# A hybrid scan, attention and MLP layer on eight cores: powers of the scan on VectorE, U's first two tiles together, four output tiles to a PSUM bank, and no root in two operands

## The chip, the cores and the metric

One Trainium2 chip, the same program on 8 cores. The metric is the device time of the slowest core in microseconds (us), the median of several executions. Engines are named as in the rows: PE is TensorE (PEld its weight loads), DVE is VectorE, ACT is ScalarE, POOL is GpSimd, SP starts most DMAs.

## The reference

One layer for 512 prompt tokens and 64 sample tokens, width 1024, everything in float32:

```python
h = rmsnorm(x, lp['norm_mix_pre'])
z = h @ lp['w_in']
u, q, k, v, g_s, g_a = jnp.split(z, [OFF_Q, OFF_K, OFF_V, OFF_GS, OFF_GA], axis=-1)
y_ssm, h_re, h_im = ssm_prompt(u32, disc, lp['ssm_c_re'], lp['ssm_c_im'])      # s[t] = a * s[t-1] + B u[t], complex, 64 x 64 states
att, win_k, win_v = swa_prompt(q, k, v, lp['attn_sinks'])                      # window of 128
y_ssm = jax.nn.gelu(y_ssm + lp['ssm_d'].astype(jnp.float32) * u32)
y_ssm = (y_ssm * jax.nn.sigmoid(y_ssm @ lp['w_glu'])).astype(x.dtype)
mixed = jax.nn.sigmoid(g_s) * (y_ssm @ lp['p_ssm']) + jax.nn.sigmoid(g_a) * (att @ lp['p_att'])
x = x + rmsnorm(mixed @ lp['w_out'], lp['norm_mix_post'])
h = rmsnorm(x, lp['norm_x_pre'])
x = x + rmsnorm(cross_attention(h, mem_kv[0], mem_kv[1], lp['w_xq'], lp['w_xo']), lp['norm_x_post'])
h = rmsnorm(x, lp['norm_ff_pre'])
x = x + rmsnorm(jnp.square(jax.nn.relu(h @ lp['w_ff1'])) @ lp['w_ff2'], lp['norm_ff_post'])
```

`rmsnorm(x, g)` is x / sqrt(mean(x^2) + eps) * g; `cross_attention` multiplies h by w_xq, attends to 256 memory rows and multiplies by w_xo.

## The kernel before

**Tiling.** Each core owns 72 tokens (a chunk of 64 of the prompt and 8 of the sample) and computes all features of them. Tokens lie along the free dimension, features on partitions. Float32 products are made of half-precision parts: a number is split in a high part (bf16 or f16) and a low part (the rest), and a product is high*high + high*low + low*high, with a fourth term where the call of `tiles` says True.

**Slabs.** All weights come as 164 slabs of 128 x 1024 float32 (512 KB), in a fixed order (ORDER): U (8), V (2), K (2), Q (8), GS (8), GA (8), PATT (8), GLU (8), PSSM (8), OUT (8), MK (8), XQ (8), MV (8), XO (8), FF1 (32), FF2 (32). SP loads them into a ring of 12 buffers that grows to 34. The high part of a slab is the upper half of its bits; the low part is one subtraction, `raw` from `raw`, made by DVE (L799) or by POOL (L406), by the table ON_POOL. TensorE needs it before the slab's matmuls (`slab_ready`). Each engine runs its instructions in written order; `lows(until)` is written between other work of DVE and makes the lows whose turn has come.

**First half.** PE makes U for five token tiles: own (72 tokens), E0, MIX, E1, E2 (`u_tile`). Each needs the gain and the high part by ACT (`gain`) and the low part by DVE (`norm_low`). The rows' roots (`row_norm`: ACT squares 1024 columns and takes a root) come from a second copy of the tokens, loaded by rows on ACT's own queue (`load_rows`), one after the other. While MIX is made, PE also turns B (`turn_bbar`), turns the own U (`turn_own`) and makes B u (`bu`, 16 groups, each copied by ACT to own_s). POOL makes `powers`, a^1 to a^128 for 32 pairs of states, by doubling, with w = 1, 2, ... 64 (L435 to L438). DVE makes own_n (the normed own tokens, L930), oL (its low part, L936), and the scan: nine blocks of eight tokens, `local(1)` to `local(7)` inside all blocks at once (L902, L904, L906), then `carried` from block to block (L912 to L920). V and K follow U on PE, then Q, the scores, GS and GA, and the state passing between chunks (the m-rounds: PE L1403, DVE L995).

**Output tiles.** PE puts each 128 x 72 product in a PSUM bank of its own (three banks in turn, `bank(n)`), and ACT or DVE reads it with one instruction per tile (`tile_out`, `attended`, `gate`, `hidden_low`).

**Second half.** `sub_layer(n, post, pre)` on DVE and ACT closes each of the three sub-layers: root of the output's mean square, gain, residual, then the next norm: xq = x_own * gain (L1146), its total, a reciprocal (L1152), xq times root (L1154), the high part xH on ACT and the low part xL on DVE (L1157); the operands of XQ and of FF1. FF1 is followed per tile by ACT relu (L617) and Square, DVE f (L1192) and fL (L1185).

Of the kernel before, what the change touches and what calls it, by code (L numbers as in the profile page):

```python
# [20 lines left out]
F16 = mybir.dt.float16  # L21
BF16 = mybir.dt.bfloat16
# [53 lines left out]
TILE_LIST = [(name, j) for name, j in SLAB_LIST if name not in ("U", "V", "MV") and (name != "FF2" or j < 8)]  # L76
TILE = {key: n for n, key in enumerate(TILE_LIST)}
TILE_ENGINE = ["dve" if name in ("K", "PATT", "PSSM") else "act" for name, _ in TILE_LIST]
# [18 lines left out]
PATT_FIRST = 4  # L97
GATES_FIRST, GATES_LAST = 2, 14
RELUS = 6
FIRST, LAST = slice(0, 6), slice(6, 8)  # L100
# [33 lines left out]
def build(nc, a):  # L134
    ctx = ExitStack()
    with ctx:
# [36 lines left out]
        x_stage = [x0, x1_]  # L173
        B0 = o
# [57 lines left out]
        fH, fL, f0, f1, *relu, tsum, _ = row(B0, ("fH", [P, FF // P, OWN], BF16), ("fL", [P, FF // P, OWN], F16), ("f0", [P, OWN]), ("f1", [P, OWN]),  # L232
                                          *[(f"relu{i}", [P, OWN]) for i in range(RELUS)], ("tsum", [P, 2, OWN]))

# [13 lines left out]
        f = [f0, f1]  # L248
        ps = ctx.enter_context(nc.psum_tensor("ps", [P, 8, 512], F32))

        def sem(name):
# [3 lines left out]
        x_loaded = [sem(f"x_loaded{i}") for i in range(5)]  # L255
        mem_loaded = [sem(f"mem_loaded{i}") for i in range(2)]
        (vecs_loaded, ident_loaded, small_loaded, bc_loaded, xres_loaded, bias_loaded, sinks_loaded, cache_loaded, pick_loaded, smk_loaded,
         smv_loaded, stored) = map(sem, (
             "vecs_loaded", "ident_loaded", "small_loaded", "bc_loaded", "xres_loaded", "bias_loaded", "sinks_loaded", "cache_loaded",
# [34 lines left out]
        def bank(n, cols=OWN):  # L294
            return ps[:, n % 3, 0:cols]
# [104 lines left out]
        def _(pool):  # L400
# [1315 lines left out]
```

## Time and profile before

| | us |
|---|---|
| median of 3 runs | 512.59 (512.3 to 513.73) |
| the profiled execution | 515.34, its span 513.2 (core 7, the slowest; the other cores from 496.7) |
| busy in the span | PE 376.5 (73%), DVE 371.8 (72%), ACT 149.6 (29%), POOL 299.0 (58%) |
| first half | U's tiles 12.8 to 96.4, V and K 101.4 to 117.3, Q to 153.5, scores and m-rounds to 225.6, y to 267.9 |
| second half | GLU 272.8, OUT from 312.4, MK from 329.1, XQ to 359.0, XO to 407.0, FF1 from 422.8, FF2 to 506.4 |

The profile is of one execution; its span leaves out 2.1 us around it. The slabs' lows take DVE 128.7 us (92 of them) and POOL 188.9 us (72).

### The profile page before, as it was taken

To read this page: it belongs to the slowest core of one execution; us is meant where nothing else is said; L and a number is where in the kernel's file an instruction comes from. 1 tells how busy PE (TensorE), PEld (TensorE's weight loads), DVE (VectorE), ACT (ScalarE), POOL (GpSimd) and SP (SyncE) were. 2 spreads that over 40 slices of the span, in tenths; PEclk is the share of its full clock that TensorE was granted. 3 is DMA by queue.
4 is the path that set the end of the run, shared out by engine and by line. 5 is a ranking of instruction groups with operands and counts; after the bars stand their busy time and mean duration, and the time that the engine had idled before them with its cause. 6 is when DMAs were issued, how large, how long until landed. Compare 5 with 4: busy or idle time off the path is not lost.

```text
span 513.2 us, 12605 instructions; the slowest of 8 cores (496.7 to 513.2 us)
## 1 busy us (share of the span) xinstructions
PE 376.5 (73%) x5458; PEld 297.8 (58%) x5458; DVE 371.8 (72%) x537; ACT 149.6 (29%) x411; POOL 299.0 (58%) x172
## 2 busy tenths in 40 slices
PE   0798899691255975699998747599997619656995
PEld 0344554271254653466997746499447619656995
DVE  4591527399955599888828698969761798999972
ACT  5748564310012623141204221123202314331000
POOL 5799959999637105908241565443295353435980
PEclk9989799987559679695899788899998858896898
DMA  8993005932237245120559999994997998998000
GB/s 223 334 308 91 0 1 147 292 133 82 83 90 239 85 125 163 42 83 0 152 222 274 321 338 335 336 344 139 324 342 274 318 352 269 327 338 330 3 5 24
DMA packets 29402, 101.18 MB, mean 197 GB/s; under 512 B 4572, under 2 KB 5468, under 8 KB 28836
## 3 DMA queue, kind: packets, MB, share of 16 engines
q1 hardware_dynamic: 28544, 97.47, 57.9%
q10 hardware_dynamic: 804, 2.92, 1.9%
q8 instruction: 43, 0.70, 0.6%
q14 instruction: 11, 0.09, 0.1%
HBM read 97.12 MB, written 3.25 MB: 196 GB/s over the span
## 4 chain that ended last, share of the span: by engine, by line
PE 52%; DVE 28%; issue 7%; DMA 6%; ACT 5%; SPq 1%; DVEq 0%; ACTq 0%
PE ps L1217 26%; PE ps L1262 5%; DVE raw L799 5%; PE ps L1539 4%; DMA raw<-in_slabs 3%; DMA rows<-in_x_rows 3%; PE ps L1466 2%; DVE pp L902 2%; PE ps L1403 2%; DVE mem_x L809 2%; PE ps L1305 2%; PE ps L1552 2%; DVE own_s L904 2%; DVE pp L915 1%; DVE pp L912 1%
## 5 line engine op out<-in xcount | busy, mean ns | idle before, releaser
L406 POOL TENSOR_TENSOR raw<-raw 128x1024 f16<-128x1024 f32 x72 | 188.9, 2638 | 141.2 <-DMA raw<-in_slabs 141.2
L799 DVE TENSOR_TENSOR raw<-raw 128x1024 f16<-128x1024 f32 x92 | 128.7, 1457 | 5.5 <-DMA raw<-in_slabs 5.4
L1262 PE MATMUL ps<-raw,hH 128*128 128x512 f16 (+3 forms) x160 | 55.3, 414 | 16.1 <-DVE raw L799 16.1
L1217 PE MATMUL ps<-oH,raw 128*128 128x72 f16 x384 | 28.6, 223 | 26.0 <-DVE raw L799 26.0
L1217 PE MATMUL ps<-xH,raw 128*128 128x72 f16 x640 | 36.6, 208 | 11.5 <-issue 5.8
L1217 PEld LDWEIGHTS ps<-oH,raw 128*128 128x128 bf16 (+1 forms) x384 | 26.4, 117 | 28.0 <-issue 27.3
L1217 PEld LDWEIGHTS ps<-xH,raw 128*128 128x128 bf16 (+1 forms) x640 | 35.9, 106 | 11.2 <-DVE xL L1157 6.1
L1217 PE MATMUL ps<-fH,raw 128*128 128x72 bf16 x512 | 37.9, 206 | 4.6 <-DVE fL L1185 3.1
L1217 PEld LDWEIGHTS ps<-fH,raw 128*128 128x128 bf16 (+1 forms) x512 | 37.4, 105 | 4.9 <-DVE fL L1185 3.2
L1217 PE MATMUL ps<-xL,raw 128*128 128x72 f16 x320 | 36.3, 208 | 5.1 <-issue 5.1
L1262 PEld LDWEIGHTS ps<-raw,hH 128*128 128x128 f16 (+1 forms) x160 | 16.9, 106 | 38.4 <-issue 16.6
L1217 PE MATMUL ps<-fL,raw 128*128 128x72 f16 x512 | 37.9, 206 | 0.0
L1217 PEld LDWEIGHTS ps<-fL,raw 128*128 128x128 bf16 (+1 forms) x512 | 37.5, 105 | 0.0
L1217 PEld LDWEIGHTS ps<-xL,raw 128*128 128x128 bf16 x320 | 33.4, 106 | 6.3 <-issue 6.3
L1262 PE MATMUL ps<-raw,hL 128*128 128x512 bf16 (+1 forms) x80 | 33.1, 414 | 0.0
L1403 PE MATMUL ps<-u_tok,turned 128*64 128x80 f32 x256 | 19.5, 282 | 15.4 <-DVE mb L995 14.0
L1217 PE MATMUL ps<-oL,raw 128*128 128x72 f16 x192 | 27.2, 223 | 0.0
L902 DVE TENSOR_TENSOR pp<-a_step,own_s 128x1152 f32<-128x1152 f32 x7 | 16.3, 2323 | 15.0 <-ACT own_s L487 14.9
L1403 PEld LDWEIGHTS ps<-u_tok,turned 128*64 128x64 f32 x256 | 13.6, 164 | 22.7 <-issue 20.1
L1217 PE MATMUL ps<-mmH,raw 128*128 128x256 f16 x128 | 23.0, 284 | 5.0 <-DVE raw L799 5.0
L436 POOL TENSOR_TENSOR p_tmp<-powers,a_pow 128x1024 f32<-128x1024 f32 (+4 forms) x11 | 24.4, 2216 | 0.0
L435 POOL TENSOR_TENSOR powers<-powers,a_pow 128x1024 f32<-128x1024 f32 (+4 forms) x11 | 19.6, 1778 | 7.9 <-DVE disc L864 7.2
(299 smaller groups left out, 1007.9 us busy)
## 6 DMA issues: line engine op xcount, KB each, us to landing
raw<-in_slabs SPq DMA_DIRECT2D x164, 512.0 KB, 10.6
rows<-in_x_rows ACTq DMA_DIRECT2D x5, 512.0 KB
x_stage<-in_x_tiles SPq DMA_DIRECT2D x4, 512.0 KB, 11.1
mem_x<-in_mem_tiles SPq DMA_DIRECT2D x2, 512.0 KB, 6.7
smk<-in_mem_k SPq DMA_DIRECT2D x1, 1024.0 KB, 13.1
smv<-in_mem_v SPq DMA_DIRECT2D x1, 1024.0 KB, 16.1
out_mem_k_new<-mkT SPq DMA_DIRECT2D x1, 1024.0 KB, 4.5
out_mem_v_new<-mv SPq DMA_DIRECT2D x1, 1024.0 KB, 5.5
```

The source lines that it names most:

```text
L406: g.tensor_tensor(low(t), raw[SLOT[t]][:], high(t), ALU.subtract).then_inc(low_pool, 1)
L435: g.tensor_tensor(powers[:, :, r, w:2 * w], powers[:, :, r, 0:w], cr, ALU.mult)
L436: seq(g.tensor_tensor(t_, powers[:, :, r, 0:w], ci, ALU.mult))
L799: v.tensor_tensor(low(t), raw[SLOT[t]][:], high(t), ALU.subtract).then_inc(low_dve, 1)
L809: last = v.scalar_tensor_tensor(x[:, k, 0:c], x[:, k, 0:c], vecs[:, gain, k:k + 1], rroot[:, 0:c], ALU.mult, ALU.mult)
L902: seq(v.tensor_tensor(pp[:], a_step[:].rearrange("p i c r -> p i (c r)").unsqueeze(2).broadcast_to(wide), by_block[:, :, j - 1].unsqueeze( ...
L904: seq(v.tensor_tensor(by_block[:, :, j], by_block[:, :, j], pp[:, 0], ALU.add))
L1217: last = mm(out, w[:, c], x[:, k0 + k], start=(start and k == 0 and p == 0), stop=(stop and k == KT - 1 and p == len(parts) - 1))
L1262: last = mm(out[:, half], x[:, k], w[:, c], start=(k == 0 and p == 0), stop=(k == KT - 1 and p == 2))
L1305: last = mm(ps[:, 6 + x % 2, c * 2 * OWN:(c + 1) * 2 * OWN], b_turn[:, m, c], uT_pad[:, m, j:j + 2, :].rearrange("p j t -> p (j t)"), star ...
L1403: last = mm(ps[64 * gi:64 * gi + 64, 6 + r // 2 % 2, o_:o_ + SLOTS * 16], turned[r % 3][:, c, 64 * gi:64 * gi + 64], u_tok[:, :, ch], star ...
L1539: last = mm(ps[:, 2 * m + half, :], x[:, k, m * P:(m + 1) * P], w[:, c], start=(k == 0 and p == 0), stop=(k == KT - 1 and p == 2))
```

## The change

It has four parts.

1. **Powers on VectorE.** The doubling leaves POOL and becomes `double(w)` on DVE, written between DVE's other work: w = 1, 2, 4 after bbar, 8 after MIX's low, 16 after the root of MIX, 32 after E1's low, 64 after own_n. own_n, double(64), oL and the lows of V and K now stand ahead of all seven local steps. a_sub (three copies out of powers) is made by DVE after the keys' banks.
2. **U own and E0 together.** PE takes the two tiles by slab in turn. x_own is loaded once and the gain reads it. The loads by rows go from ACT's queue to SP's (`by_rows`), with two buffers. The products turn_bbar, turn_own and bu are spread over MIX's slabs in another way, and ACT's gains and row norms stand in another order.
3. **Four output tiles per PSUM bank** (all but K and MK), and one ACT or DVE instruction for the four (288 columns instead of 72). GA's sigmoid is applied as the bank is read. FF1's relu and root are one DVE operation from PSUM (`hidden`); ACT squares in place and copies the high part.
4. **No root in XQ's and FF1's operands.** xq, xH and xL are made from x_own * gain; the second total of the sub-layer comes after XQ's (FF1's) third slab, and the root is applied where the bank is read.

```diff
+GROUP = {name: 1 if name in ("K", "MK") else 4 for name, _, _ in ORDER}
-TILE_ENGINE = ["dve" if name in ("K", "PATT", "PSSM") else "act" for name, _ in TILE_LIST]
+TILE_ENGINE = ["dve" if name in ("K", "PATT", "PSSM", "XQ", "FF1") else "act" for name, _ in TILE_LIST]
...
+            def by_rows(i):
+                if i >= 2:
+                    sp.wait_ge(row_root_ready, i - 1)
+                sp.dma_start(row_stage[i % 2][0:ROWS[i]], a["x_rows"][i, 0:ROWS[i]]).then_inc(rows_loaded[i % 2], 16)
...
-            def load_rows(i):
-                act.dma_start(rows[0:ROWS[i]], a["x_rows"][i, 0:ROWS[i]]).then_inc(rows_loaded, 16)
...
+            def double(w):
+
+                some = min(PAIRS, 512 // w)
+                for r0 in range(0, PAIRS, some):
+                    r = slice(r0, r0 + some)
+                    sh = [P, 2, some, w]
+                    cr, ci = (a_pow[:, c, r].unsqueeze(1).unsqueeze(3).broadcast_to(sh) for c in range(2))
+                    t_ = p_tmp[:, :, 0:some * w].rearrange("p c (r n) -> p c r n", n=w)
+                    v.tensor_tensor(powers[:, :, r, w:2 * w], powers[:, :, r, 0:w], cr, ALU.mult)
+                    seq(v.tensor_tensor(t_, powers[:, :, r, 0:w], ci, ALU.mult))
+                    v.tensor_tensor(powers[:, 0, r, w:2 * w], powers[:, 0, r, w:2 * w], t_[:, 1], ALU.subtract)
+                    seq(v.tensor_tensor(powers[:, 1, r, w:2 * w], powers[:, 1, r, w:2 * w], t_[:, 0], ALU.add))
...
             norm_low(MIX_T)
+            double(8)
             row_root_inverse(MIX_T)
+            double(16)
             norm_low(E1_T)
-
-
+            double(32)
+            norm_low(E2_T)
+            for i in (E1_T, E2_T, KV_ROWS):
+                row_root_inverse(i)
+            dve.wait_ge(rr_b_ready, 2)
+            dve.wait_ge(on_ready, 1)
+            v.tensor_tensor(own_n[:], own_n[:], rr_b[:, COL0[OWN_T]:COL0[OWN_T] + OWN].unsqueeze(1).broadcast_to([P, KT, OWN]),
+                            ALU.mult).then_inc(on_ready, 1)
+            double(64)
+            dve.wait_ge(o_ready, 1)
+            dve.wait_ge(on_ready, 2)
+            v.tensor_tensor(oL[:], own_n[:], oH[:], ALU.subtract).then_inc(o_ready, 1)
             lows(SLAB["Q", 0])
...
+            for j in range(1, SUB - 1):
+                seq(local(j))
             last = local(SUB - 1)
...
                 for i, k in enumerate((LOWER, UPPER)):
                     dve.wait_ge(sub_ready, 2 * n + i + 1)
-                    v.tensor_tensor(xq[:, k], x_own[:, k], by_feature(pre, k), ALU.mult)
+                    v.tensor_tensor(xq[:, k], x_own[:, k], by_feature(pre, k), ALU.mult).then_inc(hf_ready, 1)
+                for i, k in enumerate((LOWER, UPPER)):
+                    dve.wait_ge(hh_ready, 2 * n + i + 1)
+                    dve.wait_ge(hf_ready, 2 * n + i + 1)
+                    v.tensor_tensor(xL[:, k], xq[:, k], xH[:, k], ALU.subtract).then_inc(hl_ready, 1)
+                lows(fill[1])
...
-                for k in (LOWER, UPPER):
-                    v.tensor_tensor(xq[:, k], xq[:, k], by_token(k), ALU.mult).then_inc(hf_ready, 1)
...
+            def hidden(g):
+                dve.wait_ge(slab_done, SLAB["FF1", 4 * g + 3] + 1)
+                if g >= RELUS:
+                    dve.wait_ge(fl_ready, g + 1 - RELUS)
+                v.scalar_tensor_tensor(f[g % RELUS][:], bank(TILE["FF1", g]), 0.0, by_token(four(g)), ALU.max,
+                                       ALU.mult).then_inc(dve_emptied, 1)
...
-            u_tile(OWN_T)
+            for n, ks in ((OWN_T, [0, 1, 2]), (E0_T, [0]), (OWN_T, [3]), (E0_T, [1]), (OWN_T, [4]), (E0_T, [2]), (OWN_T, [5]), (E0_T, [3, 4]),
+                          (OWN_T, [6]), (E0_T, [5]), (OWN_T, [7]), (E0_T, [6, 7])):
+                u_tile(n, ks=ks)
...
             total(2)
+            tiles("FF1", 0, 3, xH, xL, False, ready=(hl_ready, 4))
             total(3)
-            tiles("FF1", 0, 32, xH, xL, False, ready=(hl_ready, 4))
+            tiles("FF1", 3, 32, xH, xL, False)
```

DVE before, from the lows of V and K on (L799) through the first local steps (L902 to L906), with E2's low (L824), the roots' reciprocals (L815) and own_n (L930):

```order
L799 TENSOR_TENSOR raw<-raw 128x1024 [waits w_loaded11]
L902 TENSOR_TENSOR pp<-a_step,own_s 128x1152 [waits bu_cp]
L904 TENSOR_TENSOR own_s<-own_s,pp 128x9x64 [waits dve_seq]
L906 TENSOR_TENSOR own_s<-own_s,pp 128x9x64 [waits dve_seq]
L824 TENSOR_TENSOR hL<-x_stage,hH 128x8x128 [waits h_high,dve_seq]
```

The lows of V and K come first and the steps begin as soon as B u is copied; the waits for the roots stand between them.

DVE in the change, from E2's low (L773) and the roots (L764) through own_n (L875), the first of the four rounds of double(64) (L830 to L833), and what follows them:

```order
L773 TENSOR_TENSOR hL<-x_stage,hH 128x8x128 [waits h_high,dve_seq]
L764 RECIPROCAL rr<-row_root 128x1 [waits row_root_ready] x3
L875 TENSOR_TENSOR own_n<-own_n,rr_b 128x576 [waits on_ready,rr_b_ready]
L830 TENSOR_TENSOR powers<-powers,a_pow 128x2x8x64
L831 TENSOR_TENSOR p_tmp<-powers,a_pow 128x1024
L832 TENSOR_TENSOR powers<-powers,p_tmp 128x8x64 [waits dve_seq]
L833 TENSOR_TENSOR powers<-powers,p_tmp 128x8x64
```

```order
L880 TENSOR_TENSOR oL<-own_n,oH 128x576 [waits on_ready,o_ready]
L748 TENSOR_TENSOR raw<-raw 128x1024 [waits w_loaded8]
L748 TENSOR_TENSOR raw<-raw 128x1024 [waits w_loaded9]
L748 TENSOR_TENSOR raw<-raw 128x1024 [waits w_loaded10]
L748 TENSOR_TENSOR raw<-raw 128x1024 [waits w_loaded11]
L889 TENSOR_TENSOR pp<-a_step,own_s 128x1152 [waits bu_cp]
```

The lows of V and K (L748) and the first local step (L889) now stand behind own_n and the doubling, that is behind the last of the roots.

## Rows read from the trace of the kernel before

**Rows 1.** Stretches: length, busy PE, PEld, DVE, ACT, POOL; PEclk, DMA share, GB/s.
```profile
117.40:133.80 16.40, 0.00 (x0) 0.01 (x1) 16.23 (x9) 0.00 (x0) 16.40 (x7) 0.60 0.12 36
133.80:154.00 20.20, 10.18 (x192) 9.93 (x192) 14.21 (x32) 2.04 (x9) 7.30 (x4) 0.56 0.37 110
...
465.00:506.40 41.40, 36.83 (x1009) 36.46 (x1007) 32.31 (x33) 2.19 (x8) 28.29 (x4) 0.87 0.19 73
```

**Rows 2.** DVE timeline, ops that ended long idle times: start, us, [idle before <- releaser].
```profile
50.08 2.26 DVE L824 TENSOR_TENSOR hL<-x_stage,hH 128x1024 f16<-128x1024 f32 x1 [8.68 <-ACT hH L487]
...
73.93 1.36 DVE L902 TENSOR_TENSOR pp<-a_step,own_s 128x1152 f32<-128x1152 f32 x1 [14.94 <-ACT own_s L487]
...
98.04 0.16 DVE L815 RECIPROCAL rr<-row_root 128x1 f32<-128x1 f32 x1 [8.85 <-ACT row_root L498]
```

**Rows 3.** Chain of waits, the end of VectorE's block and Q on PE: start, us, what.
```profile
144.92 1.30 DVE raw L799
146.36 7.15 PE ps L1217 x144
```

**Rows 4.** DVE timeline: four lows, two local steps, the keys' bank.
```profile
52.26 6.73 DVE L799 TENSOR_TENSOR raw<-raw 128x1024 f16<-128x1024 f32 x4
...
111.64 1.36 DVE L902 TENSOR_TENSOR pp<-a_step,own_s 128x1152 f32<-128x1152 f32 x1
...
113.03 0.76 DVE L904 TENSOR_TENSOR own_s<-own_s,pp 128x576 f32<-128x576 f32 x1
...
115.30 3.05 DVE L902 TENSOR_TENSOR pp<-a_step,own_s 128x1152 f32<-128x1152 f32 x1
...
118.38 2.33 DVE L904 TENSOR_TENSOR own_s<-own_s,pp 128x576 f32<-128x576 f32 x1
...
130.69 0.42 DVE L942 TENSOR_TENSOR kT<-ps,rr_b 128x264 f32<-128x264 f32 x1
```

**Rows 5.** POOL timeline: one operation of the powers, and lows of slabs.
```profile
54.18 5.91 POOL L437 TENSOR_TENSOR powers<-powers,p_tmp 128x512 f32<-128x512 f32 x1
...
114.64 13.15 POOL L406 TENSOR_TENSOR raw<-raw 128x1024 f16<-128x1024 f32 x5
...
124.79 10.60 POOL L406 TENSOR_TENSOR raw<-raw 128x1024 f16<-128x1024 f32 x4
...
139.39 1.90 POOL L406 TENSOR_TENSOR raw<-raw 128x1024 f16<-128x1024 f32 x1 [4.00 <-DMA raw<-in_slabs]
```

**Rows 6.** Chain of waits in FF1 and FF2.
```profile
436.07 2.56 issue
438.63 5.55 PE ps L1217 x125
...
472.25 1.21 DVE raw L799
473.60 32.84 PE ps L1217 x928
```

**Rows 7.** ACT timeline (ACTq: its DMA queue) between U's tiles and own_n.
```profile
49.95 1.10 ACT L534 ACTIVATE u_tok<-ps,rr 128x1024 f32<-128x1024 f32 x1
...
76.12 1.06 ACT L487 ACTIVATE hH<-x_stage 128x1024 f16<-128x1024 f32 x1
...
88.30 0.35 ACTq L490 DMA_DIRECT2D rows<-in_x_rows  x1
...
96.54 1.06 ACT L495 ACTIVATE rows<-rows 128x1024 f32<-128x1024 f32 x1 [7.54 <-DMA rows<-in_x_rows]
...
98.32 1.81 ACT L607 ACTIVATE own_n<-x_own,vecs 128x72 f32<-128x72 f32 x7
```

**Rows 8.** DVE timeline: the last operations ahead of FF1.
```profile
415.22 1.18 DVE L1117 TENSOR_REDUCE tsum<-sq 128x72 f32<-128x288 f32 x2
...
420.19 2.52 DVE L1157 TENSOR_TENSOR xL<-xq,xH 128x288 f16<-128x288 f32 x2
```

**Rows 9.** Groups by line: DVE's operation f in FF1 (busy, mean ns, idle before).
```profile
L1192 DVE TENSOR_TENSOR f<-relu 128x72 f32<-128x72 f32 x32 | 17.0, 532 | 5.1 <-ACT relu L617 2.0
```

More of the change, by code:

```diff
@@ L570, in _ @@
                 copy(b_turn[:, 2 * r:2 * r + 2].rearrange("p m c q -> p (m c q)"), ps[:, 5 + r % 2, :]).then_inc(bt_cp, 1)
-            def own_turned(half):
+            act.wait_ge(tabs_clear, 2)
+            for half in range(2):
                 act.wait_ge(ut_ps, half + 1)
@@ L579, in own_turned @@
                 copy(uT[:, m], src).then_inc(ut_cp, 1)
-            act.wait_ge(tabs_clear, 2)
-            own_turned(0)
-            gain(E1_T)
-            u_out(E0_T)
-            own_turned(1)
+                if half == 0:
+                    row_norm(MIX_T)
             def bu_out(x):
@@ L673, in _ @@
             last.then_inc(atth_ready, 1)
-            for i in range(GATES_LAST, len(GATES)):
-                gate_out(i)
-            act.wait_ge(*emptied(TILE["GA", 7]))
-            s_.activation(ga[:], ga[:], ACT.Sigmoid).then_inc(gates_ready, 1)
+            tile_out(("GA", 1), ga[:, four(1)], ACT.Sigmoid)
             act.wait_ge(yd_ready, 1)
@@ L777, in _ @@
             sub_layer(1, "XO", False)
-            for j in range(32):
-                if j >= RELUS:
-                    act.wait_ge(f_ready, j + 1 - RELUS)
-                tile_out(("FF1", j), relu[j % RELUS][:], ACT.Relu)
-                act.wait_ge(*emptied(TILE["FF1", j]))
-                s_.activation(fH[:, j], relu[j % RELUS][:], ACT.Square).then_inc(fh_ready, 1)
+            for g in range(8):
+                act.wait_ge(*emptied(TILE["FF1", g]))
+                seq(s_.activation(f[g % RELUS][:], f[g % RELUS][:], ACT.Square))
+                copy(fH[:, four(g)], f[g % RELUS][:]).then_inc(fh_ready, 1)
             sub_layer(2, "FF2", True)
@@ L943, in _ @@
                 lows(SLAB["Q", 1 + j])
+            for part, c in ((0, 0), (1, 1)):
+                v.tensor_copy(a_sub[:, :, part], powers[:, c, :, 1:SUB + 1].rearrange("p r t -> p t r"))
+            seq(v.tensor_scalar(a_sub[:, :, 2], powers[:, 1, :, 1:SUB + 1].rearrange("p r t -> p t r"), -1.0, None, ALU.mult))
             dve.wait_ge(smp_done, 1)
-            dve.wait_ge(sub_powers, 1)
             for b in range(1, BLOCKS - 1):
@@ L1206, in slab_ready, with tile @@
                 pe.wait_ge(low_pool if ON_POOL[t] else low_dve, LOW_COUNT[t])
-            def tile(n, t, xh, xl, four, cols=OWN, k0=0, start=True, stop=True):
+            def tile(out, t, xh, xl, four, k0=0, start=True, stop=True):
                 slab_ready(t)
                 hi, lo = high(t), low(t)
-                out = bank(n, cols)
                 for k in range(KT):
@@ L1486, in _ @@
             squares(1, msq, P)
[L1487 removed]
+            tiles("OUT", 0, 8, mixH, mixL, True, ready=(mixl_ready, 2))
             def total(n):
```

454 lines of the change are left out of this document (197 added, 257 removed).

## The prediction

> **What bounds the kernel now.** I read the table of stretches first. Its columns are start and end, length, then busy time of the five engines. Between 117.4 and 133.8 us TensorE does nothing while VectorE is busy 16.23 us of 16.40, and it is idle for half of the next 20 us [rows 1]. The VectorE timeline says why. VectorE idled 8.68, 14.94 and 8.85 us before 98 us [rows 2], and then has a solid block. It holds the local steps of the scan (L902, L904, L906), the keys' bank (L942) and the low halves of the Q slabs (L799), and TensorE can go on only when the last of these, Q2's, is through. The chain of waits goes the same way: a VectorE low at 144.92, then TensorE from 146.36 [rows 3]. So the end of the first half hangs on when VectorE's block starts and how much is in it.
>
> In the block a local step costs 1.36 + 0.76 + 0.76 us plus gaps, 2.97 in all, where GpSimd is quiet, and 3.05 and 2.33 for a short one where GpSimd makes lows [rows 4]. Between 115.3 and 130.7 two steps that would take 5.94 us took 15.4, and beside them GpSimd made 6.2 lows (five in 13.15 us, four in 10.60; alone one takes 1.90) [rows 5]. So each GpSimd low costs VectorE (15.4 - 5.94) / 6.2 = 1.53 us.
>
> Late in the kernel, FF1's tiles are paced by TensorE's own gaps: runs of about 125 matmuls, and 2.56 us of "issue" before one of 5.55, a little less at the others, some 7.1 us per run on the mean; after 473.6 us, 928 matmuls take 32.84 us, 0.0354 us each [rows 6].
>
> **Part 1, the start of VectorE's block.** In the change's excerpt the three waits on the rows' roots stand before own_n in one place, no longer between local steps. ACT is what own_n waits for: before, it waited 7.54 us for the last of its own loads of rows [rows 7]. These loads move to SP with two buffers, so only the last one, for keys and values, is exposed. U and E0 interleaved by slab bring the products forward, and a gain, its high half and a u_out are no longer ahead of ACT's copies of the turned U. They are worth 2.2 (76.12 less the 73.9 at which the copies ended), 1.06 and 1.10 [rows 7], together 4.3: the last of ACT's sixteen B.u copies, which released VectorE at 73.93 [rows 2], comes at 69.6. Then ACT does two u_outs (2.2), the diagonals (three small ones, 0.8), the gain of E2 (2.4) with its high half (1.06), and the square and root of E1 (1.5), all by [rows 7]: 77.6. The last load of rows may go only then. Before, it took 8.2 us from its issue at 88.30 to its use at 96.54, while slabs shared the DMA engines [rows 7]. Now the Q slabs queue behind it on SP, so I take 4.8, with 2 and 8 as ends. From the square to the end of own_n's gain on ACT it is 3.7 us (96.54 to 100.2) [rows 7]. That gives **86.1 us** for VectorE's own_n, where the block began at 98.04 [rows 2]: **-11.9 us**, between -14.7 and -8.7.
>
> **Part 2, what is in the block.** The powers up to 32 stand in time in which VectorE idled (32 us by [rows 2]). An operation with 576 elements takes 0.76, one with 1152 takes 1.36 [rows 4], so one with 512 some 0.7 and one with 1024 some 1.25. double(1) to double(32) are at most 21 us by these, and their cover holds. The last, double(64), does not lie there: it follows own_n and precedes oL and the lows of V and K. It has four rounds of two 1024-element and two 512-element operations: 4 x (1.30 + 1.30 + 0.73 + 0.75) = **16.3 us**. GpSimd, free of powers, makes four lows of Q beside it, and GS0 to GS3 beside the local steps: 8 x 1.53 = **12.2 us**. The block is then own_n 0.8, double(64) 16.3, oL 0.8, four lows 5.1, seven steps 7 x 2.97 = 20.8, and 12.2: 55.9 us. It ends at 142.0, where the keys' bank was read at 130.69 before [rows 4]: **+11.3 us**. What is queued behind double(64): TensorE finishes E2 at about 91.5 and waits for V0's low until 111.
>
> From the keys' bank to the end of Q2's low it was 15.5 us (130.69 to 146.2). Three operations for a_sub come in (+1.0), and the carried steps and the lows between them lose their neighbours on GpSimd, which has run out of landed slabs (-3.5): 13.0. Q2's low ends at 155.0 for 146.2: **+8.8 us**. Scores, softmax and carries follow as before.
>
> The rule that speaks hardest here is in the Trainium skill, "SBUF — State Buffer", section "Who interferes with whom": an operation of VectorE with two inputs in SBUF contends with GpSimd's reads and the loser blocks outright. Taken as the whole 1.90 of a low, the sum would be 8 x 0.37 = 3 us worse; the rows show 1.53 of 1.90, and the sum goes by them.
>
> **Part 3, four tiles to a bank.** FF1's 32 operations f on 72 elements take 0.53 each, 17.0 in all [rows 9]; an operation with 576 takes 0.76 [rows 4], so eight with 288 take under 6. The saving lies where TensorE is the bound, so I count 0 for it. At the four places where the last tile's operation is awaited (GLU to PSSM, PSSM to OUT, XQ to scores, FF2 to the end) a larger one is exposed: +0.3 each at least; the lows of slabs that stood between the small ones come sooner or later by one. Up to OUT's start I take -1.6 (the patt, yg and mix operations are out of VectorE's way), at MK +1.3 (mem_root and mem_high moved), at the cross scores +1.3 (a new multiplication by the root, two lows behind it): **+1.0** together, -1 to +3.
>
> **Part 4, the root leaves XQ's and FF1's operands.** In the sub-layer before FF1 the second sum (tsum, 415.22), a low, a reciprocal and the product of xq and root stand between xq's first product and xL at 420.19 [rows 8]; they leave the path: **-4.9 us** at FF1's start. At XQ it is hidden behind MK's tiles and gives nothing. FF1 doesn't hand this on. TensorE is ahead by 4.9 - 1.0 = 3.9 us, or 3.9 / 7.1 x 125 = 69 matmuls, when the slabs stop coming (after 465 us the DMA engines work 0.19 of 41.4 us [rows 1], so at about 473), and from there those are worth 69 x 0.0354 = 2.4 us. So the +1.0 and the -4.9 together become -2.4, and the stop at 472.25 for a low [rows 6] goes with the grouping (-1.2). The tail has larger groups (+0.5). Parts 3 and 4: -2.4 - 1.2 + 0.5 = **-3.1 us**, between -6 and +1.
>
> On those gaps the Trainium skill, "Runtime: NRT & Kernel Launch", section "Instruction fetch mechanics", says that crossing a block of 256 instructions is mostly hidden. Were they hidden here, FF1's gain would stay whole and the time be 1.5 us lower; the gaps in [rows 6] come once in about 125 matmuls with their weight loads, so the trace disagrees and the sum goes by it.
>
> **The sum.** +8.8 - 3.1 = +5.7. The profiled execution took 515.34, 2.75 us above the median of 512.59, and I take the same distance: 512.6 + 5.7 = **518.3 us**. A measurement of this kernel can tell about 0.3% (1.5 us) from no change.
>
> **The rivals.**
> (a) *GpSimd does not get in between.* On VectorE back-to-back operations ran at 1.68 a low (6.73 for four) at 52.26, while GpSimd's L437 of 512 elements took 5.91 [rows 4, 5]: there VectorE kept the port and GpSimd starved. If double(64) and the steps run dense in the same way, the 12.2 us fall away, the block ends at 129.8, and the time is 518.3 - 12.2 = **506.1, faster**. It decides as soon as more than half of the eight lows cost nothing (below 512). Against it: the steps at 115.30 to 130 were dense too, and were slowed. Chance 0.22.
> (b) *Groups of four make TensorE wait in FF1.* Per group VectorE has 2.7 lows of 1.3, one f operation and one fL, some 5.2 alone and 6.0 beside GpSimd's; TensorE needs 5.55 for a run of 125 matmuls [rows 6]. f is needed four tiles late, and the bank before it is freed later. Then 8 x 0.5 us and the loss of the gain of part 4 come on top: **523**, slower. Chance 0.15.
> (c) *The rows land early.* The last load takes 2 us and ACT is through 1.3 us sooner than I have it; own_n starts at 82 and the sum becomes +1.6: **514.2**, at the edge of no change. Chance 0.15; if double(64)'s operations are shorter by a tenth too, it falls within 0.3%.
> The change says what it does; that it fails to is no rival here, since the excerpts show double(64) ahead of V's lows.
>
> **How the numbers follow.** The forecast has 0.48 (514.5 to 522), (a) 0.22, (b) 0.15, (c) 0.15. Faster: (a) and a part of (c), 0.27. Same: most of what lies between 511 and 514, 0.11. Slower: 0.62. The range must take in (a) and (b) for 8 in 10: 505.5 to 524.0; the forecast's own is 514.5 to 522.
>
> **What would show it.** own_n on VectorE near 86 us; four rounds of powers until about 109, with GpSimd's lows of Q inside, those VectorE operations at over 2 us; TensorE idle from 91.5 to 111, and again from 127 to 142; the keys' bank near 142, Q2's tile near 155; no reciprocal between xq and xL ahead of FF1; gaps of 2 to 3 us in FF1 as before. I am wrong if the powers' 1024-element operations stay at 1.3 beside GpSimd's lows, or if TensorE starts V before 105.

## The result: 1.0% slower

The changed kernel takes 518.1 us (median of 4 runs, 516.42 to 520.29), the kernel before 513.13 beside it; the ratio is 1.010, with a 95% interval from 1.006 to 1.014. The forecast was 518.3 us, 5.7 above the 512.6 of the kernel before; measured beside each other the two differ by 5.0. Some executions of any kernel here run slower, with a lower granted clock on some cores: the ratios and their intervals leave these out, the medians of the experiments below do not. The profiled execution of the changed kernel took 516.42 us, its span 514.6 (core 0, the slowest; the others from 504.4).

Its table of stretches has the first two of [rows 1] and one more ahead of them; the columns are those of [rows 1]:

```profile
101.40:117.40 16.00, 6.90 (x48) 5.02 (x48) 15.72 (x22) 0.00 (x0) 0.00 (x0) 0.61 0.03 4
117.40:133.80 16.40, 8.01 (x73) 6.73 (x72) 16.05 (x11) 0.84 (x2) 8.80 (x4) 0.81 0.37 126
133.80:154.00 20.20, 3.04 (x48) 2.90 (x48) 19.20 (x43) 0.00 (x0) 3.79 (x2) 0.50 0.17 53
```

TensorE is less than half busy in all three; in the first of them it was busy 15.88 us in the kernel before. VectorE is as busy as before in the first two (15.72 and 16.23 us then) and busier in the third (14.21 then). GpSimd, which has no powers to make any longer, works 0, 8.80 and 3.79 us in them, where it worked 15.75, 16.40 and 7.30. TensorE's timeline names the stops (start, us, operation, [idle before, releaser]):

```profile
110.50 0.37 PE L1322 MATMUL ps<-raw,hH 128*128 128x256 bf16 x1 [19.09 <-DVE raw L748]
...
142.72 0.22 PE L1198 MATMUL ps<-oH,raw 128*128 128x72 f16 x1 [17.30 <-DVE raw L748]
...
154.85 0.24 PE L1198 MATMUL ps<-oH,raw 128*128 128x72 f16 x1 [9.09 <-DVE raw L748]
```

V waits 19.09 us for its first low half, Q0 17.30 us, Q2 9.09 us, each time for VectorE. VectorE's timeline shows why, and answers to [rows 2, 4]:

```profile
85.78 0.76 DVE L875 TENSOR_TENSOR own_n<-own_n,rr_b 128x576 f32<-128x576 f32 x1 [2.28 <-ACT own_n L575]
86.45 1.22 DVE L830 TENSOR_TENSOR powers<-powers,a_pow 128x1024 f32<-128x1024 f32 x1
87.59 1.22 DVE L831 TENSOR_TENSOR p_tmp<-powers,a_pow 128x1024 f32<-128x1024 f32 x1
88.84 2.27 DVE L832 TENSOR_TENSOR powers<-powers,p_tmp 128x512 f32<-128x512 f32 x1
...
92.88 2.92 DVE L831 TENSOR_TENSOR p_tmp<-powers,a_pow 128x1024 f32<-128x1024 f32 x1
...
98.73 2.80 DVE L830 TENSOR_TENSOR powers<-powers,a_pow 128x1024 f32<-128x1024 f32 x1
...
101.45 1.21 DVE L831 TENSOR_TENSOR p_tmp<-powers,a_pow 128x1024 f32<-128x1024 f32 x1
...
109.06 4.97 DVE L748 TENSOR_TENSOR raw<-raw 128x1024 f16<-128x1024 f32 x4
113.91 1.36 DVE L889 TENSOR_TENSOR pp<-a_step,own_s 128x1152 f32<-128x1152 f32 x1
...
127.40 2.33 DVE L891 TENSOR_TENSOR own_s<-own_s,pp 128x576 f32<-128x576 f32 x1
...
140.95 0.42 DVE L915 TENSOR_TENSOR kT<-ps,rr_b 128x264 f32<-128x264 f32 x1
...
148.12 1.93 DVE L907 TENSOR_TENSOR own_s<-own_s,pp 128x64 f32<-128x64 f32 x1
...
153.50 3.80 DVE L748 TENSOR_TENSOR raw<-raw 128x1024 f16<-128x1024 f32 x3
```

own_n starts at 85.78 (98.04 was the start of the old block). double(64) runs from 86.45 to 107.75 with its operations at 1.22 and 0.69 us where GpSimd is quiet, and at 2.8 to 2.9 and 2.27 where it is not. The lows of V and K end at 114.0, the first local step starts at 113.91, and the keys' bank is read at 140.95. GpSimd's side, answering to [rows 5]:

```profile
88.11 2.45 POOL L420 TENSOR_TENSOR raw<-raw 128x1024 f16<-128x1024 f32 x1 [80.09 <-DMA raw<-in_slabs]
92.43 2.29 POOL L420 TENSOR_TENSOR raw<-raw 128x1024 f16<-128x1024 f32 x1 [1.87 <-DMA raw<-in_slabs]
...
119.70 1.90 POOL L420 TENSOR_TENSOR raw<-raw 128x1024 f16<-128x1024 f32 x1 [19.25 <-DMA raw<-in_slabs]
...
126.34 5.14 POOL L420 TENSOR_TENSOR raw<-raw 128x1024 f16<-128x1024 f32 x2 [0.98 <-DMA raw<-in_slabs]
```

The idle time of 80.09 us in the first row is what the powers have left behind on GpSimd.

One execution's slowest core is one of eight with spans up to 16 us apart, so the stages are compared by their means over the eight cores of the profiled executions, read from each core's timeline (us):

| moment | before | changed | difference | forecast |
|---|---|---|---|---|
| the keys' bank (VectorE) | 127.8 | 139.8 | +12.0 | +11.3 |
| end of Q2's low | 145.8 | 153.6 | +7.8 | +8.8 |
| end of the last mixL (OUT may start) | 307.4 | 312.1 | +4.6 | +7.2 |
| end of the last mmL (MK may start) | 320.1 | 328.8 | +8.7 | +8.5 |
| first exp of the cross scores (ACT) | 359.5 | 369.9 | +10.4 | +9.8 |
| end of xL ahead of FF1 | 415.5 | 420.7 | +5.2 | +4.9 |
| start of ACT's last square of FF2's output | 497.9 | 502.9 | +5.0 | +5.2 |
| end | 504.3 | 510.1 | +5.8 | +5.7 |

The forecast's column is the sum of its terms up to that moment.

### The profile page after: what moved, and what is told of

It reads as the page before. It is cut to its first block, busy times and chain, and to the rows that moved or that the text cites. A ratio compares the mean times of both kernels' runs of the same rounds, so it can differ in the third digit from the quotient of the medians.

```text
span 514.6 us, 12251 instructions; the slowest of 8 cores (504.4 to 514.6 us)
## 1 busy us (share of the span) xinstructions
PE 366.6 (71%) x5458; PEld 290.7 (56%) x5458; DVE 371.1 (72%) x535; ACT 129.5 (25%) x300; POOL 211.1 (41%) x88
## 4 chain that ended last, share of the span: by engine, by line
PE 46%; DVE 35%; ACT 7%; issue 7%; DMA 4%; SPq 1%; DVEq 0%; ACTq 0%
PE ps L1198 25%; DVE raw L748 7%; PE ps L1511 4%; DMA raw<-in_slabs 3%; PE ps L1443 2%; DVE pp L889 2%; PE ps L1380 2%; DVE mem_x L758 2%; PE ps L1524 2%; DVE own_s L893 2%; DVE own_s L905 2%; PE ps L1287 1%; DVE powers L830 1%; DVE p_tmp L831 1%; DVE own_s L891 1%
## 5 line engine op out<-in xcount | busy, mean ns | idle before, releaser
L420 POOL TENSOR_TENSOR raw<-raw 128x1024 f16<-128x1024 f32 x72 | 192.6, 2688 | 244.8 <-DMA raw<-in_slabs 244.7
L748 DVE TENSOR_TENSOR raw<-raw 128x1024 f16<-128x1024 f32 x92 | 133.2, 1512 | 4.0 <-DMA raw<-in_slabs 3.9
L1242 PE MATMUL ps<-raw,hH 128*128 128x512 bf16 (+3 forms) x160 | 53.1, 403 | 14.9 <-DVE raw L748 12.4
L1198 PEld LDWEIGHTS ps<-xH,raw 128*128 128x128 bf16 (+1 forms) x640 | 34.1, 103 | 20.7 <-issue 9.0
L1198 PE MATMUL ps<-fH,raw 128*128 128x72 bf16 x512 | 36.1, 203 | 4.9 <-issue 4.3
L1198 PEld LDWEIGHTS ps<-fL,raw 128*128 128x128 bf16 (+1 forms) x512 | 35.8, 103 | 4.5 <-issue 4.5
L1242 PEld LDWEIGHTS ps<-raw,hH 128*128 128x128 f16 (+1 forms) x160 | 16.6, 104 | 36.0 <-issue 15.4
L1198 PE MATMUL ps<-fL,raw 128*128 128x72 f16 x512 | 36.1, 203 | 0.0
L1322 PE MATMUL ps<-raw,hH 128*64 128x256 bf16 (+3 forms) x48 | 9.3, 307 | 19.1 <-DVE raw L748 19.1
L1198 PEld LDWEIGHTS ps<-oL,raw 128*128 128x128 bf16 x192 | 22.0, 116 | 0.0
L970 DVE TENSOR_TENSOR mb<-ps,bbar 128x320 f32<-128x320 f32 x32 | 14.2, 484 | 8.6 <-PE ps L1380 7.9
```

The lines of the kernel that those rows point to most:

```text
L420: g.tensor_tensor(low(t), raw[SLOT[t]][:], high(t), ALU.subtract).then_inc(low_pool, 1)
L748: v.tensor_tensor(low(t), raw[SLOT[t]][:], high(t), ALU.subtract).then_inc(low_dve, 1)
L970: last = v.tensor_tensor(mb[o2_ % 2][c][:], sums, b2, ALU.mult)
L1198: last = mm(out, w[:, c], x[:, k0 + k], start=(start and k == 0 and p == 0), stop=(stop and k == KT - 1 and p == len(parts) - 1))
L1242: last = mm(out[:, half], x[:, k], w[:, c], start=(k == 0 and p == 0), stop=(k == KT - 1 and p == 2))
```

## The experiments

Each kernel is the changed one with an edit, timed in five rounds beside the kernel before; a ratio is to the kernel before, with its interval. 0.001 is half a microsecond. The changed kernel, run again on another chip as a yardstick, had 1.0116 [1.0082, 1.0150], median 518.9.

> The changed kernel as it is, as the yardstick for the three kernels beside it. Every theory expects 1.010 of the kernel before, between 1.006 and 1.014.

### double(64) ahead of own_n

```diff
             norm_low(MIX_T)
             double(8)
+            double(16)
             row_root_inverse(MIX_T)
-            double(16)
+            double(32)
             norm_low(E1_T)
-            double(32)
+            double(64)
             norm_low(E2_T)
...
-            double(64)
             dve.wait_ge(o_ready, 1)
```

> The changed kernel with double(16), (32) and (64) each written one place earlier, so that double(64) stands before E2's low instead of behind own_n. Theory A (VectorE's block is the bound and double(64) is 14.9 us of it, GpSimd's four lows of Q cost the same wherever VectorE is dense): own_n stays near 85.8 us, V0's low ends near 93 instead of 110, the keys' bank is read 15 us earlier than in the changed kernel (126 instead of 141 on the slowest core), and all of it arrives at the end: 518.1 - 14.9 = 503.2 us, between 501 and 506. Rival B (behind the block something else takes over, such as K's tiles on TensorE or the slabs' DMAs): the keys' bank comes earlier but the time falls by less than 7 us, above 511. Rival C (GpSimd's four lows found VectorE only because of double(64)): the bank comes 21 us earlier and the time is 497.

Measured: 501.87 us, ratio 0.983 [0.981, 0.986], so 14 to 15 us less than the changed kernel (1.010 to 1.012). On the mean over cores V0's low ends at 88.7 instead of 109.1, the keys' bank is read at 125.6 instead of 139.8 (-14.2), and all later stages are 14 to 16 us earlier. Its VectorE timeline:

```profile
88.30 0.76 DVE L876 TENSOR_TENSOR own_n<-own_n,rr_b 128x576 f32<-128x576 f32 x1 [2.28 <-ACT own_n L575]
...
90.48 5.12 DVE L748 TENSOR_TENSOR raw<-raw 128x1024 f16<-128x1024 f32 x4
95.48 1.36 DVE L889 TENSOR_TENSOR pp<-a_step,own_s 128x1152 f32<-128x1152 f32 x1
96.87 2.33 DVE L891 TENSOR_TENSOR own_s<-own_s,pp 128x576 f32<-128x576 f32 x1
...
101.61 2.93 DVE L889 TENSOR_TENSOR pp<-a_step,own_s 128x1152 f32<-128x1152 f32 x1
...
128.80 0.42 DVE L915 TENSOR_TENSOR kT<-ps,rr_b 128x264 f32<-128x264 f32 x1
```

own_n is followed by oL and the lows at once. The local steps take longer than in the changed kernel (2.93, 2.33 and 2.33 us for the second one), since the eight lows of GpSimd, made one behind the other, now fall on them:

```profile
92.61 23.75 POOL L420 TENSOR_TENSOR raw<-raw 128x1024 f16<-128x1024 f32 x8 [84.59 <-DMA raw<-in_slabs]
```

Theory A holds. The 14.9 us of double(64) were the whole of it, GpSimd's four lows cost the same in another place, and nothing behind took over as the bound.

### V's and K's lows ahead of own_n

```diff
-            for i in (E1_T, E2_T, KV_ROWS):
+            for i in (E1_T, E2_T):
                 row_root_inverse(i)
+            lows(SLAB["Q", 0])
+            row_root_inverse(KV_ROWS)
...
-            lows(SLAB["Q", 0])
             by_block = own_s[:].rearrange("p (b j) c r -> p b j (c r)", j=SUB)
```

> The changed kernel with the four lows of V and K ahead of the last root (keys and values) and own_n, in VectorE's idle time from 79 to 83 us. Theory A (VectorE's block is the bound): its length falls by 5.0 us, own_n comes up to 0.8 us later, TensorE starts V at 92 instead of 111 and that by itself gives nothing: 518.1 - 4.5 = 513.6 us, between 512 and 515. Rival B (what costs is TensorE's stop before V): the start of V 19 us earlier gives more than 10 us, below 508. Rival C (V and K done earlier free their slabs, and GpSimd's lows of GS0 to GS3 fall into double(64) as well): the block is no longer than now and the gain the same as in A, since eight lows cost 12.5 us in either place.

Measured: 513.21 us, ratio 1.006 [1.003, 1.010]. The keys' bank comes 3.7 us earlier on the mean (136.1), the end 4.1 us; by the ratios it is 2 to 3 us. TensorE had V's first low 29 us earlier (80.1 for 109.1), and that gave nothing by itself. Rival B falls; A's 4.5 is nearly reached by the cores' means and not by the ratios. GpSimd's eight lows all fell on double(64) here, as rival C had it, and cost VectorE 13 us as in the changed kernel.

### GpSimd waits for the last local step

```diff
+            pool.wait_ge(smp_done, 1)
             while todo[0] < SLAB["GA", 5]:
                 lows(todo.pop(0))
```

> The changed kernel with one wait more: GpSimd makes its first low (Q1's) only when VectorE's last local step is through. Theory A (each GpSimd low costs VectorE about 1.56 us while both read SBUF): double(64) takes 14.9 instead of 21.2 us, the seven steps 20.8 instead of 27.0, and the keys' bank is read 12.5 us earlier, at 128.5 on the slowest core. The eight lows, 15 us of GpSimd's time, then run beside the carried steps and slow those; part of the 12.5 is given back: 510 us, between 506 and 515. Rival B (the slow operations have another cause, such as the DMAs of the slabs): the bank stays near 141, GpSimd's lows come 30 us late, and the time is 520 or more.

Measured: 517.59 us, ratio 1.010 [1.006, 1.013]: no change. (In the profiled execution, which took 513.85, the cores end 3.1 us earlier on the mean than in that of the changed kernel; the ratio does not bear it out.) The timelines show a gain, and its loss:

```profile
87.69 1.22 DVE L831 TENSOR_TENSOR powers<-powers,a_pow 128x1024 f32<-128x1024 f32 x1
88.83 1.22 DVE L832 TENSOR_TENSOR p_tmp<-powers,a_pow 128x1024 f32<-128x1024 f32 x1
...
103.21 0.75 DVE L881 TENSOR_TENSOR oL<-own_n,oH 128x576 f16<-128x576 f32 x1
...
108.72 1.34 DVE L890 TENSOR_TENSOR pp<-a_step,own_s 128x1152 f32<-128x1152 f32 x1
...
129.43 0.42 DVE L916 TENSOR_TENSOR kT<-ps,rr_b 128x264 f32<-128x264 f32 x1
...
132.54 0.41 DVE L916 TENSOR_TENSOR kT<-ps,rr_b 128x264 f32<-128x264 f32 x1
132.87 3.76 DVE L919 COPY a_sub<-powers 128x256 f32<-128x256 f32 x2
...
138.68 1.81 DVE L900 TENSOR_TENSOR pp<-a_sub,own_s 128x64 f32<-128x64 f32 x1
...
147.81 1.93 DVE L903 TENSOR_TENSOR pp<-a_sub,own_s 128x64 f32<-128x64 f32 x1
```

```profile
129.60 20.06 POOL L420 TENSOR_TENSOR raw<-raw 128x1024 f16<-128x1024 f32 x10 [121.58 <-DVE own_s L894]
```

double(64) runs undisturbed: its sixteen large operations take 14.9 us, from 87.69 to 102.5, the steps at 2.98 us each, and the keys' bank is read at 127.4 on the mean, 12.3 us earlier than in the changed kernel (12.5 expected). Then GpSimd makes ten lows from 129.60 to 149.66, and beside them a_sub's three operations and the first carried steps take 1.7 to 2.1 us each, which take 0.22 to 0.38 alone. Q2's low ends at 154.2 on the mean, for 153.6. So theory A's cost per low holds within 0.2 us, but my estimate of the total (510) was wrong: an operation is held up by about 1.6 us per low of GpSimd however small it is, so that postponed lows cost on small operations what they had cost on large ones.

### The root of the second memory tile

```diff
                 if g == 0:
                     mem_high(0)
                     mem_squares(1)
+                    mem_root(1)
...
-                    if n == 0 and g == 1:
-                        mem_root(1)
```

This came out of the profile of the changed kernel, where mmL, the low half of the memory tokens that MK needs, ended 4.0 us later behind mixL than before (MK's first product stood 18.8 us behind OUT's first, for 15.4). ACT takes that root behind the first four tiles of OUT, where it had been behind the first two; VectorE and then TensorE wait:

```profile
322.41 0.95 DVE L756 RECIPROCAL rroot<-root 128x128 f32<-128x128 f32 x1 [4.62 <-ACT root L657]
...
330.18 1.22 DVE L1064 TENSOR_TENSOR mmL<-mem_x,mmH 128x1024 f16<-128x1024 f32 x1 [1.12 <-ACT mmH L463]
```

```profile
332.75 0.37 PE L1198 MATMUL ps<-mmH,raw 128*128 128x256 f16 x1 [5.67 <-DVE raw L748]
```

> The changed kernel with ACT's root of the second memory tile taken ahead of mixH's second half instead of behind the first four tiles of OUT. In the changed kernel VectorE idled 4.62 us for that root and TensorE 5.67 us ahead of MK. Theory A (this wait is on the path): MK starts 4 to 4.6 us earlier, and the time falls by 4 us, between 3 and 5. Rival B (MK's start is not what the cross scores wait for; the first sub-layer's total and roots are): the gain is under 1.5 us.

Measured: 514.85 us, ratio 1.006 [1.003, 1.008], beside 1.012 of the changed kernel: 3 us, the lower end of A. ACT's root is taken at 315.69 and VectorE no longer waits for it; what is left is

```profile
321.93 0.93 DVE L755 RECIPROCAL rroot<-root 128x128 f32<-128x128 f32 x1
322.90 5.26 DVE L757 SCALAR_TENSOR_TENSOR mem_x<-mem_x,vecs,rroot 128x128 f32<-128x128 f32 x8
333.20 1.23 DVE L1063 TENSOR_TENSOR mmL<-mem_x,mmH 128x1024 f16<-128x1024 f32 x1 [5.03 <-ACT mmH L463]
```

5.03 us for mmH, the high half, which ACT now makes only behind OUT's last tiles. On the mean over cores mmL ends 14.9 us behind mixL, for 16.7 in the changed kernel and 12.7 before, and MK's first product stands 16.4 us behind OUT's first: 2.5 us earlier, where theory A had 4 to 4.6.

### The root back in FF1's operands

```diff
+                if n == 1:
...
+                    dve.wait_ge(total_root, 2 * n + 2)
+                    seq(v.reciprocal(rroot[:, 0:OWN], root[:, 0:OWN]))
+                    for k in (LOWER, UPPER):
+                        v.tensor_tensor(xq[:, k], xq[:, k], by_token(k), ALU.mult).then_inc(hf_ready, 1)
...
-            tiles("FF1", 0, 3, xH, xL, False, ready=(hl_ready, 4))
             total(3)
-            tiles("FF1", 3, 32, xH, xL, False)
+            tiles("FF1", 0, 32, xH, xL, False, ready=(hl_ready, 4))
```

> The changed kernel with the root back in FF1's operands (second total, reciprocal and the product of xq and root ahead of xH and xL, the multiplication at the output by ones instead, so that the instruction is the same). XQ stays as changed. Theory A (FF1 is paced by TensorE's gaps while slabs come, so a later start is partly made up): xL of FF1 is ready 5 us later, the last VectorE low half of f about 3 us later, the end 2.4 us later: 520.5 us, between 519.5 and 522. Rival B (nothing is made up): the whole 5 us arrive: 523.1. Rival C (FF1 is bound by the slabs' arrival): the end does not move, 518.1.

Measured: 521.6 us, ratio 1.019 [1.015, 1.023], on a chip where the changed kernel had not run; the cores' mean end was only 1.0 us later than the changed kernel's. That could be A or B, so it was run again beside it.

> The kernel with the root back in FF1's operands once more, now beside the changed kernel on one chip, since the first run gave a ratio to before of 1.019 +-0.004, which is 4.6 us more than the changed kernel's 1.010 had been, while the mean end of its eight cores was only 1.0 us later. Theory A (a part is made up in FF1 and FF2): 2.4 us more than the changed kernel beside it, between 1 and 3.5. Theory B (nothing is made up): 5 us more, between 4 and 6.

Measured: 521.38 us, ratio 1.016 [1.012, 1.019], the changed kernel beside it 1.012: 2.3 us. From ACT's square of XO's last tiles to the end of xL it is 14.1 us on the mean over cores instead of 8.9, which is 5.2 us more; the last fL is 4.5 us later by the same measure and the end 3.1. So about half of what FF1's start gains is given back by the end: A fits best, but the two intervals overlap and do not shut out B or C.

### One FF1 tile per bank and instruction

```diff
-GROUP = {name: 1 if name in ("K", "MK") else 4 for name, _, _ in ORDER}
+GROUP = {name: 1 if name in ("K", "MK", "FF1") else 4 for name, _, _ in ORDER}
...
+                v.scalar_tensor_tensor(f[j // 4 % 2][:, j % 4], bank(TILE["FF1", j])[:, j % 4], 0.0, rroot[:, 0:OWN], ALU.max,
+                                       ALU.mult).then_inc(dve_emptied, 1)
```

> The changed kernel with one PSUM bank, one VectorE and two ACT instructions per FF1 tile again instead of per four tiles (root and relu stay one operation from PSUM). Theory A (the grouping saves VectorE time that TensorE waits for only at FF2's start): 1.2 us slower than the changed kernel beside it, between 0 and 2.5. Rival B (groups of four make TensorE wait in FF1): single tiles are faster, by 2 to 4 us. Rival C (VectorE paces FF1 as a whole, so that its small operations are on the path): 5 us slower or more.

Measured: 519.5 us, ratio 1.014 [1.010, 1.018], beside 1.012: 1 us slower by the ratios, 2.5 to 3 by the mean end of the cores. Groups of four do not make TensorE wait; rival (b) of the prediction falls. The two intervals overlap, so the 1 us is not shown by itself.

### Versions better than both

> The changed kernel with three moves together: the doublings one place earlier (first run of this: 14 us), the lows of V and K ahead of the last root (2 us by the timed runs, 3.7 us at the keys' bank), ACT's root of the second memory tile earlier (3 us). Theory A (VectorE's block between own_n and Q2's low is the bound of the first half and stays it, MK's start one of the second): they add up, 19 to 22 us less than the changed kernel, a ratio to before of 0.972, between 0.966 and 0.977; the keys' bank near 121 us. Rival B (with a block that short, TensorE's K tiles, done at about 108, or the slabs bound it): less than 16 us.

The three edits above together (doublings earlier, V's and K's lows first, mem_root earlier): 496.6 us, ratio 0.969 [0.964, 0.973], and 0.969 [0.966, 0.972] when run again. That is 3.1% faster than the kernel before. The gain of 21 to 22 us is what theory A had, and VectorE's block still binds: TensorE waits 19.06 us ahead of Q0.

```profile
124.73 0.22 PE L1198 MATMUL ps<-oH,raw 128*128 128x72 f16 x1 [19.06 <-DVE raw L747]
...
137.00 0.24 PE L1198 MATMUL ps<-oH,raw 128*128 128x72 f16 x1 [9.23 <-DVE raw L747]
```

> The three moves once more, beside the kernel with the late double(64), so that the two are compared on one chip: 0.969 of the kernel before.

For the next two the local steps' functions stand earlier in the text, and three steps go into the idle time:

```diff
             norm_low(E1_T)
+            lows(SLAB["Q", 0])
+            dve.wait_ge(bu_cp, 2 * KT)
+            seq(local(1))
+            seq(local(2))
             norm_low(E2_T)
+            seq(local(3))
...
-            double(64)
             dve.wait_ge(o_ready, 1)
```

In the first, GpSimd waits for a semaphore that VectorE raises after double(32), and makes the sixteen operations of double(64) and the last square of a_pow ahead of its lows.

> The changed kernel with double(64) on GpSimd, which is idle from 8 to 88 us there, the lows of V and K and three of the seven local steps ahead of own_n in VectorE's idle time, and ACT's root of the second memory tile earlier. Theory A (VectorE's block is the bound until it meets K's tiles on TensorE, done at about 108 us): behind own_n there are only oL and four steps, 13.5 us and GpSimd's lows of Q at up to 6.3; the keys' bank is read near 109 us, 31 us earlier than in the changed kernel, and 26 to 33 us arrive: a ratio to before of 0.95 to 0.96. Rival B (GpSimd's doubling, 26 us of operations with two inputs in SBUF, contends with the local steps and comes late itself): the bank is not read before 118 and the kernel is no better than with the three moves, 0.97. Rival C (the cover is used up elsewhere: the softmax waits for the powers, or the slabs for Q and GS come no sooner): the bank is early and the gain is lost by the scores.

With double(64) on GpSimd: 501.55 us, ratio 0.977 [0.970, 0.983]. Rival B. On one core the doubling began at 59.80, its sixteen operations ended at 98.92 and the last square of a_pow at 104.0, beside VectorE's lows and local steps, which were slowed in their turn; own_n came at 92.5 on the mean instead of 84.4 in the changed kernel.

```profile
64.62 5.99 POOL L439 TENSOR_TENSOR powers<-powers,p_tmp 128x512 f32<-128x512 f32 x1
70.57 1.29 POOL L440 TENSOR_TENSOR powers<-powers,p_tmp 128x512 f32<-128x512 f32 x1
```

```profile
62.70 6.81 DVE L766 TENSOR_TENSOR raw<-raw 128x1024 f16<-128x1024 f32 x4
71.56 1.52 DVE L846 TENSOR_TENSOR pp<-a_step,own_s 128x1152 f32<-128x1152 f32 x1 [2.05 <-ACT own_s L482]
```

The 64.62 row is the pattern of rival (a): GpSimd's operation, 1.29 us when alone, took 5.99 beside four lows of VectorE back to back.

In the second they are VectorE's again, later:

```diff
             lows(SLAB["GS", 0])
+            double(64)
```

> The changed kernel with all powers on VectorE, the lows of V and K and three of the seven local steps in the idle time ahead of own_n (where GpSimd has nothing to do), double(64) behind the last low of the Q slabs, while TensorE makes the last Q tiles and the scores, and ACT's root of the second memory tile earlier. Theory A (VectorE's work between own_n and Q2's low is the bound; what is left there is oL, four steps of 2.97 us and GpSimd's lows at 1.56 each): the keys' bank is read at 106 to 109 us, where TensorE's K tiles (done at about 108) take over as the bound, Q2's low ends near 122, double(64) ends near 145 and is then what the softmax waits for: a ratio to before of 0.960, between 0.953 and 0.966, better than the three moves (0.969). Rival B (double(64) beside GpSimd's lows of GS and GA delays the softmax by all that was won): no better than 0.969.

With double(64) behind the Q slabs' lows: 501.56 us, ratio 0.979 [0.975, 0.982]. The keys' bank came at 111.6 on the mean and Q2's low at 126.4, 10 us earlier than with the three moves; but double(64) then ran from 130.3 to 156.5 on the slowest core, 26 us instead of 15, beside seven lows of GpSimd, and the scores' first operation came 6 us later than with the three moves. Rival B. Of the four places tried for double(64) (behind own_n, ahead of it, on GpSimd, behind the Q slabs' lows), the idle time ahead of own_n is the one where it costs next to nothing; GpSimd has no slabs there.

## Why the prediction came out

The time came out within 0.2 us of the forecast, and the difference to the kernel before within 0.7 (5.0 for 5.7). That is closer than its steps were: the sum for parts 1 and 2 and the sum for parts 3 and 4 missed by about 1 us each, in opposite directions, and that they cancel is luck.

**The start of the block.** 86.1 expected, 85.78 measured on the slowest core; on the mean over cores the last root's reciprocal, with which the block began before, stood at 96.0, and own_n now starts at 84.4. No run took part 1 by itself, so its gain is read from the traces alone. The last load of rows, priced at 4.8 us with wide ends because no row showed it alone, took 4.5 (E1's root at 76.98 for 0.30 on ACT, the square of the last rows at 81.83).

**What is in it.** 55.9 us expected from own_n to the keys' bank, 55.2 measured (85.78 to 140.95). double(64) took 21.3 where 16.3 and four times 1.53 had been summed: its operations are a little shorter alone (1.22 and 0.69), and each GpSimd low costs 1.6. The seven steps took 27.0, with four lows at 1.55 in them. The run in which GpSimd waits and the one with the doublings earlier show both terms by themselves, so for these two cause and size are shown and not only argued. The rule of the Trainium skill, "SBUF — State Buffer", section "Who interferes with whom" (a VectorE operation with two SBUF inputs and a GpSimd read exclude each other, and the loser blocks) is borne out. A 0.22 us operation took 1.8 to 1.9 beside a low of 1.90; so it waits for nearly all of the other's time, 1.6 to 1.7 us. From the keys' bank to Q2's low 13.0 was expected and 13.8 measured.

**Part 3 is the step that failed.** +1.0 us was expected up to the cross scores, and +2.6 came (from +7.8 to +10.4). OUT's start gained 3.2 us against the end of Q2's low instead of 1.6. The term "at MK +1.3 (mem_root and mem_high moved)" was 4.0 (12.7 to 16.7 us from mixL to mmL; 3.4 by MK's first product). I had counted the longer way through ACT and missed that the root's new place is behind a group of four tiles of OUT, not behind two single ones, so that VectorE and TensorE stand for it; the run with the earlier root took 2.5 us of it away at MK's first product and 3 us in the time, and its rows show the rest at mem_high, which now stands behind all of OUT's tiles. From there to the cross scores it was another 1.7, where the forecast had 1.3 for the new product at XQ and the lows behind it. No run took these two apart, or shows what gave OUT's start its 3.2.

**Part 4.** 4.9 us expected at FF1's start and 5.2 measured; the rows that answer to [rows 8] are these:

```profile
420.47 2.52 DVE L1118 TENSOR_TENSOR xq<-x_own,vecs 128x288 f32<-128x288 f32 x2
423.13 0.83 DVE L1122 TENSOR_TENSOR xL<-xq,xH 128x288 f16<-128x288 f32 x2
...
425.14 1.21 DVE L1089 TENSOR_REDUCE tsum<-sq 128x72 f32<-128x288 f32 x2
429.21 0.60 DVE L1130 RECIPROCAL rroot<-root 128x72 f32<-128x72 f32 x1 [2.86 <-ACT root L684]
```

xL follows xq at once, and the second sum and the reciprocal stand behind it. What the end keeps was put at 2.4 of a head start of 3.9 by TensorE's gaps, which is 3.2 of 5.2; the run with the root put back gives 2.3 by the ratios and 3.1 by the cores' means. From the cross scores to FF2's last square the changed kernel gained 5.4 us where the forecast had 4.6 (-2.4 - 1.2 and the 1.0 made up), and the single-tile run puts 1 to 3 of them down to the grouping of FF1's tiles, for 1.2 in the sum. The tail cost 0.8 for 0.5.

So parts 1 and 2 came to +7.8 on the mean of the cores (+8.8 expected) and parts 3 and 4 to -2.0 (-3.1 expected). The two errors of about 1 us cancel in the sum.

**The rivals.** (a), GpSimd not getting in between, fell: eight lows cost 12.6 us. Its sign, a starved GpSimd, does exist, but beside VectorE's lows, which do not wait for each other. In the run with the doublings earlier the first of GpSimd's eight lows took 5.99 us (92.61 to 98.59): it stood beside three of VectorE's lows and the first operation of a step, none of them held up, and the first one held up was the next, at 96.87, which waits for a result. But such a wait is not needed: in double(64) only every second operation has one (L830 and L832), and of the 32 operations that GpSimd held up in it on the eight cores 14 were the others (8 times L831, as at 92.88 above, and 6 times L833). What lets GpSimd in at one place and not at the other stays open. (b) fell by the single-tile run. (c) fell: own_n came at 85.8, not 82.

What stays open: why FF1's head start shrinks to about half. The forecast's account, TensorE's gaps of a set number of matmuls while the slabs stream, gives about the right size, but no run changed the gaps themselves, and the slabs come later than it had them: from 465.0 to 506.4 us the DMA engines work a share of 0.39 in the changed kernel, for 0.19 before [rows 1].

## What to carry to other kernels

An engine's idle time is only worth something if the work put there does not stand behind the wait that ends it: the same sixteen operations cost 14 to 15 us behind own_n and next to nothing ahead of it, in front of E2's low. Where two engines hold each other up, as VectorE and GpSimd do here, taking work off one of them also moves the rest of its work: GpSimd, freed of the powers, took up its lows just when VectorE's critical block ran, and each cost 1.6 us there, beside large and small operations alike. When small instructions are grouped, whatever was hung between them moves with the group, and the waits on it are to be counted anew.

## What the runs showed of the hardware

A VectorE operation of 0.22 us and one of 1.22 us are held up by the same 1.6 us by a GpSimd low of 1.90 (0.22 became 1.82 to 1.93, 1.22 became 2.80 to 2.92), and one of 0.38 (a_sub's third) by 1.7, to 2.09. The operation kT, with one input from PSUM and one from SBUF, took 0.41 in the midst of GpSimd's ten lows (at 132.54), no more than alone (0.42). The two copies of a_sub (one SBUF input, strided, float32) did not get off: 3.76 us for two, where they take 0.68. The Trainium skill, "SBUF — State Buffer", section "Who interferes with whom", says that copies can contend when they run in a mode that uses both port pairs. The trace agrees in so far as these copies were slowed; no run here shows in which mode they ran.
